# Merge of two branches: pooled branch first, landing tiles kept for the output weights, weighing ahead of the gate products

## The edit

The order of inputs and products becomes b, then a. The landing tiles are six tiles of a buffer that outlives the merge and one spare tile; once the inputs are split, four of them hold the w_mod columns (in place of a buffer of their own), and three take tiles of w_out. The other four w_out tiles are loaded when all weighing is done, the last in the project block. The router's weights are loaded in the merge. VectorE weighs block m before its gate products, and block 1 is weighed after the products of block 0. The modulation sums run on TensorE at the end of the merge. The project block computes its first tile k by k. The function `ahead` of the loads is as before: block m+1's weights, block m's gates, block m's w_mod columns.

```diff
-    STAGES = 3
+    STAGES = STAGE + 1
     MC = D // (KT // 2)
+    ORDER = list(range(KT, KA)) + list(range(KT))
+    PARTS = (("b", KT, KA), ("a", 0, KT))
...
+        ones = sb("ones", [P, P])
+        weighed = sb("weighed", [P, 2, D])
+        landing = [stage[:, i, :] for i in range(STAGE)] + [spare[:]]
+        w_mod = [stage[:, 2 * i:2 * i + 2, :].rearrange("p r (k n) -> p (r k) n", n=MC) for i in range(2)]
...
+            def load_part(m, slot, part):
+
+                at = m * P if isinstance(m, int) else sp.snap(m * P)
+                lo, hi, w = (0, KT, w_a) if part == "a" else (KT, KA, w_b)
+                if not (isinstance(m, int) and m < 2):
+                    sp.wait_ge(pool_w.sem, pool_w.after(m - 2, "head_a" if part == "b" else "tail_a"))
+                landed = s_first if isinstance(m, int) and m == 0 and part == "b" else s_w[slot]
+                sp.dma_start(w_raw[:, slot, lo:hi, :], w[:, :, bass.ds(at, P)]).then_inc(landed, 16)
+
             def load_block(m, slot):
-
-                at = m * P if isinstance(m, int) else sp.snap(m * P)
-                if not (isinstance(m, int) and m < 2):
-                    sp.wait_ge(pool_w.sem, pool_w.after(m - 2, "tail_b"))
-                sp.dma_start(w_raw[:, slot, 0:KT, :], w_a[:, :, bass.ds(at, P)]).then_inc(s_w[slot], 16)
-                sp.dma_start(w_raw[:, slot, KT:KA, :], w_b[:, :, bass.ds(at, P)]).then_inc(s_w[slot], 16)
+                load_part(m, slot, "b")
+                load_part(m, slot, "a")
...
-                    sp.dma_start(w_mod[:, slot], mod_columns[:, :, bass.ds(at, MC)]).then_inc(s_mod[slot], 16)
-
-            def load_input(k):
-                if k >= STAGES:
-                    sp.wait_ge(v_in, k - STAGES + 1)
+                    sp.dma_start(w_mod[slot], mod_columns[:, :, bass.ds(at, MC)]).then_inc(s_mod[slot], 16)
+
+            def load_input(i):
+                if i >= STAGES:
+                    sp.wait_ge(v_in, i - STAGES + 1)
+                k = ORDER[i]
                 src = dram["og"][k * P:(k + 1) * P, :] if k < KT else dram["yb"][(k - KT) * P:(k - KT + 1) * P, :]
-                sp.dma_start(landing[k % STAGES][:], src).then_inc(s_in[k % STAGES], 16)
-
-            load_block(0, 0)
-            for k in range(KA):
-                load_input(k)
-                if k == STAGES:
+                sp.dma_start(landing[i % STAGES], src).then_inc(s_in[i % STAGES], 16)
+
+            load_part(0, 0, "b")
+            for i in range(KA - KT):
+                load_input(i)
+            load_part(0, 0, "a")
+            for i in range(KA - KT, KA):
+                load_input(i)
+                if i == STAGES:
                     load_block(1, 1)
-            sp.wait_ge(pool_set, 2)
+            sp.wait_ge(pool_set, 3)
             sp.dma_start(gates[0:1, 0, :], dram["b_mod"][0:1, 2 * D:3 * D]).then_inc(s_bias, 16)
             sp.dma_start(gates[0:1, 1, :], dram["b_mod"][0:1, 5 * D:6 * D]).then_inc(s_bias, 16)
             load_gates(0)
+            sp.wait_ge(v_in, KA)
             load_modulation(0, 0)
+            for k in range(HELD):
+                sp.dma_start(landing[4 + k], w_out[:, k, :]).then_inc(s_in[4 + k], 16)
+            sp.dma_start(router[:], dram["w_router"].rearrange("a (k p) e -> p (a k) e", p=P)).then_inc(s_in[4], 16)
...
+            def split_block(m, i, landed):
+                for part, lo, hi in PARTS:
+                    if isinstance(m, int) and m == 0 and part == "b":
+                        pool.wait_ge(s_first, 16)
+                    else:
+                        pool.wait_ge(s_w[i], landed)
+                    pool.wait_ge(pe_m.sem, pe_m.after(m - 1, part))
+                    pool.tensor_tensor(w_head[:, lo:hi], w_raw[:, i, lo:hi], zero[:].unsqueeze(2).broadcast_to([P, hi - lo, P]),
+                                       ALU.add).then_inc(pool_w.sem, 1)
+                    pool.wait_ge(pool_w.sem, pool_w.after(m, "head_" + part))
+                    pool.tensor_tensor(w_tail[:, lo:hi], w_raw[:, i, lo:hi], w_head[:, lo:hi].bitcast(F32),
+                                       ALU.subtract).then_inc(pool_w.sem, 1)
...
+            split_block(0, 0, 16)
+            split_block(1, 1, 32)
+            with pool.Fori(1, KT // 2) as j:
                 for i in range(2):
-                    m = 2 * j + i
-                    pool.wait_ge(s_w[i], 32 * (j + 1))
-                    for part, lo, hi in (("a", 0, KT), ("b", KT, KA)):
-                        pool.wait_ge(pe_m.sem, pe_m.after(m - 1, part))
-                        pool.tensor_tensor(w_head[:, lo:hi], w_raw[:, i, lo:hi], zero[:].unsqueeze(2).broadcast_to([P, hi - lo, P]),
-                                           ALU.add).then_inc(pool_w.sem, 1)
-                        pool.wait_ge(pool_w.sem, pool_w.after(m, "head_" + part))
-                        pool.tensor_tensor(w_tail[:, lo:hi], w_raw[:, i, lo:hi], w_head[:, lo:hi].bitcast(F32),
-                                           ALU.subtract).then_inc(pool_w.sem, 1)
+                    split_block(2 * j + i, i, 32 * j + 16 * (i + 1))
...
+            pe.wait_ge(pool_set, 3)
+            pe.wait_ge(v_mod.sem, v_mod.after(KT - 1, f"r{KT - 1}"))
+            pe.wait_ge(v_m.sem, v_m.after(KT - 2, "sum"))
+            for g, ps in enumerate((ps_a[0], ps_b[0])):
+                for half in range(2):
+                    cols = slice(half * N512, (half + 1) * N512)
+                    last = pe.matmul(ps[:, cols], ones[:], gates[:, g, cols], start=True, stop=True)
+                last.then_inc(pe_sum, 1)
+            pe.wait_ge(v_m.sem, v_m.after(KT - 1, "gb"))
+            for m in range(2 * KT):
+                last = pe.matmul(ps_b[1][:, m:m + 1], weighed[:, m // KT, m % KT * P:(m % KT + 1) * P], ones[:, 0:1], start=True, stop=True)
+            last.then_inc(pe_sum, 1)
 
         @block.scalar
         def _(act):
-            for k in range(KA):
-                act.wait_ge(s_in[k % STAGES], 16 * (k // STAGES + 1))
-                act.activation(in_head[:, k, :], landing[k % STAGES][:], ACT.Copy).then_inc(act_in, 1)
+            for i, k in enumerate(ORDER):
+                act.wait_ge(s_in[i % STAGES], 16 * (i // STAGES + 1))
+                act.activation(in_head[:, k, :], landing[i % STAGES], ACT.Copy).then_inc(act_in, 1)
+            act.wait_ge(v_mod.sem, v_mod.after(KT - 1, f"r{KT - 1}"))
+            for k in range(HELD, STAGE + 1):
+                act.dma_start(landing[k - HELD], w_out[:, k, :]).then_inc(s_in[k - HELD], 16)
+            for g, ps in enumerate((ps_a[0], ps_b[0])):
+                act.wait_ge(pe_sum, g + 1)
+                act.activation(gates[:, g, :], ps[:], ACT.Copy)
...
+            def gated(m, i):
+                v.wait_ge(pe_m.sem, pe_m.after(m, "b"))
+                v.wait_ge(s_gate[1], 16 * (m + 1))
+                v.tensor_tensor(gate[:, 1, :], ps_b[i][:], gate[:, 1, :], ALU.mult).then_inc(v_m.sem, 1)
+                v.wait_ge(pe_m.sem, pe_m.after(m, "a"))
+                v.wait_ge(s_gate[0], 16 * (m + 1))
+                v.tensor_tensor(gate[:, 0, :], ps_a[i][:], gate[:, 0, :], ALU.mult).then_inc(v_m.sem, 1)
+                v.wait_ge(v_m.sem, v_m.after(m, "ga"))
+                v.tensor_tensor(y[:, bass.ds(m, 1), :].rearrange("p a t -> p (a t)"), gate[:, 0, :], gate[:, 1, :], ALU.add).then_inc(v_m.sem, 1)
+
+            gated(0, 0)
+            weigh(0, 0)
+            weigh(0, 1)
+            gated(1, 1)
+            with v.Fori(1, KT // 2) as j:
                 for i in range(2):
-                    m = 2 * j + i
-                    v.wait_ge(pe_m.sem, pe_m.after(m, "a"))
-                    v.wait_ge(s_gate[0], 16 * (m + 1))
-                    v.tensor_tensor(gate[:, 0, :], ps_a[i][:], gate[:, 0, :], ALU.mult).then_inc(v_m.sem, 1)
-                    v.wait_ge(pe_m.sem, pe_m.after(m, "b"))
-                    v.wait_ge(s_gate[1], 16 * (m + 1))
-                    v.tensor_tensor(gate[:, 1, :], ps_b[i][:], gate[:, 1, :], ALU.mult).then_inc(v_m.sem, 1)
-                    v.wait_ge(v_m.sem, v_m.after(m, "gb"))
-                    v.tensor_tensor(y[:, bass.ds(m, 1), :].rearrange("p a t -> p (a t)"), gate[:, 0, :], gate[:, 1, :], ALU.add).then_inc(v_m.sem, 1)
                     weigh(j, i)
+                    gated(2 * j + i, i)
+            bias = keep["cols"][:, 3 * KT:5 * KT].rearrange("p (g k) -> p g k", k=KT)
+            v.wait_ge(pe_sum, 3)
+            v.tensor_tensor(weighed[:, :, 0:KT], ps_b[1][:, 0:2 * KT].rearrange("p (g k) -> p g k", k=KT), bias, ALU.add).then_inc(v_mod.sem, 1)
+            v.wait_ge(v_mod.sem, v_mod.after(KT - 1, f"r{KT - 1}") + 1)
+            v.tensor_copy(keep["shift2"][:], weighed[:, 0, 0:KT]).then_inc(v_mod.sem, 1)
+            v.scalar_tensor_tensor(out=keep["scale2"][:], in0=weighed[:, 1, 0:KT], scalar=1.0, in1=keep["cols"][:, R_N2:R_N2 + KT],
+                                   op0=ALU.add, op1=ALU.mult).then_inc(v_mod.sem, 1)
...
```

(136 more changed lines are left out.)

## The computation

```python
y_a = o_gated @ w_a                                   # 1024 x 1024 by 1024 x 1024
y_b = pool_branch(z[..., P_OFF:GA_OFF], ...) @ w_b    # 1024 x 512 by 512 x 1024
y = sigmoid(z_ga) * y_a + sigmoid(z_gb) * y_b
new_hx = hx + g1x * (y @ w_out)
vx = modulate(rms_norm(new_hx, norm2_g), sh2x, sc2x)  # then router and experts
# sh1, sc1, g1, sh2, sc2, g2 = split(silu(c) @ w_mod + b_mod, 6)
```

## The kernel as it stood

| what | us |
|---|---|
| median of 3 runs | 1991.55 (1990.95 to 1995.58) |
| the profiled execution: its time | 1997.21 |
| its span | 1995.1 |
| TensorE busy | 1781.9 (89% of the span) |
| VectorE busy | 1309.2 (66%) |
| ScalarE busy | 755.8 (38%) |
| GpSimd busy | 655.9 (33%) |
| mean granted TensorE clock | 0.957 of full |

### Profiler output for the unedited kernel

One profiled execution on the slowest core, in us unless ns is written; L12 is line 12 of the kernel. 1 busy time (PEld: TensorE's weight loads), 2 busy tenths in 40 slices (PEclk: granted clock), 3 DMA queues, 4 the chain that ended last, 5 costly groups with the idle time before them and its releaser, 6 DMA issues. The chain is left out here.

```text
span 1995.1 us, 30600 instructions
## 1 busy us (share of the span) xinstructions
PE 1781.9 (89%) x11747; PEld 1475.1 (74%) x11747; DVE 1309.2 (66%) x1416; ACT 755.8 (38%) x915; POOL 655.9 (33%) x389
## 2 busy tenths in 40 slices
PE   5999999999999999999959979934899999999982
PEld 3788777878788787878747858833788787878872
DVE  5770036465564747465538874585899999999983
ACT  4110112223231323322220004441777777777762
POOL 2353342434251514334324410023042332423322
PEclk9999999999999999999989989966999999999996
DMA  8323310101010101111148753242999999999985
GB/s 301 108 84 105 104 43 22 42 25 50 26 42 21 47 16 47 30 33 50 41 147 270 241 197 124 103 185 69 386 379 380 391 374 391 384 382 389 376 311 200
DMA packets 172991, 345.02 MB, mean 173 GB/s; under 512 B 9128, under 2 KB 99981, under 8 KB 172815
## 3 DMA queue, kind: packets, MB, share of 16 engines
q1 hardware_dynamic: 160980, 304.39, 42.0%
q0 software_dynamic: 4608, 16.78, 3.3%
q10 hardware_dynamic: 7354, 23.19, 3.1%
HBM read 308.68 MB, written 35.65 MB: 173 GB/s over the span
## 5 line engine op out<-in xcount | busy, mean ns | idle before, releaser
L2085 DVE TENSOR_TENSOR e_w_tail<-e_w_raw,e_w_head 128x2048 fp32r<-128x2048 f32 x122 | 272.6, 2286 | 9.2 <-ACT e_w_head L1998 9.2
L1998 ACT ACTIVATE e_w_head<-e_w_raw 128x2048 fp32r<-128x2048 f32 x128 | 236.2, 1904 | 16.5 <-DMA e_w_raw<-in_w_e_gate 8.4
L86 PE MATMUL h_ps_z<-ux_head,h_w_head 128*128 128x512 f32 (+1 forms) x560 | 209.4, 374 | 0.0
L88 PE MATMUL h_ps_z<-ux_head,h_w_tail 128*128 128x512 f32 (+1 forms) x560 | 204.7, 366 | 0.0
L87 PE MATMUL h_ps_z<-ux_tail,h_w_head 128*128 128x512 f32 (+1 forms) x560 | 204.7, 366 | 0.0
L1907 POOL TENSOR_TENSOR e_settled<-e_zero_u 128x1 uint32<-128x1 uint32 x16 | 122.6, 7665 | 235.0 <-DVE e_rows L2124 235.0
L86 PE MATMUL h_ps_z<-ux_head,first_head 128*128 128x512 f32 (+1 forms) x352 | 135.4, 385 | 19.4 <-POOL h_w_tail L765 14.5
L2090 DVE TENSOR_TENSOR e_w_tail<-e_w_raw,e_w_head 128x2048 fp32r<-128x2048 f32 x64 | 143.7, 2288 | 8.2 <-ACT e_w_head L2004 8.2
L763 POOL TENSOR_TENSOR h_w_head<-h_w_raw,h_zeros 128x512 fp32r<-128x512 f32 x54 | 58.5, 1083 | 239.0 <-PE h_ps_z L88 235.2
L88 PE MATMUL h_ps_z<-ux_head,first_tail 128*128 128x512 f32 (+1 forms) x352 | 131.3, 373 | 0.0
L87 PE MATMUL h_ps_z<-ux_tail,first_head 128*128 128x512 f32 (+1 forms) x352 | 131.1, 373 | 0.0
(11 more groups left out here) (303 smaller groups left out, 4346.3 us busy)
## 6 DMA issues: line engine op xcount, KB each, us to landing
e_w_raw<-in_w_e_gate SPq DMA_DIRECT2D x64, 1024.0 KB, 9.9
e_w_raw<-in_w_e_up SPq DMA_DIRECT2D x64, 1024.0 KB, 7.3
e_w_raw<-in_w_e_down SPq DMA_DIRECT2D x64, 1024.0 KB, 7.1
m_w_mod<-in_w_mod SPq DMA_DIRECT2D x16, 1024.0 KB, 5.6
h_w_raw<-in_w_in SPq DMA_DIRECT2D x54, 256.0 KB, 2.9
first_raw<-in_w_in SPq DMA_DIRECT2D x36, 256.0 KB, 2.9
wmod<-in_w_mod SPq DMA_DIRECT2D x8, 1024.0 KB, 9.7
m_gate<-scr_gates SPq DMA_DIRECT2D x16, 512.0 KB, 4.4
```

The lines of the kernel that those rows point to most:

```text
L86: pe.matmul(out, w[0], x[0], start=start, stop=False)
L88: return pe.matmul(out, w[1], x[0], start=False, stop=stop)
L1998: act.activation(w_head[:, n % SPLIT], w_raw[:, n % RAW], ACT.Copy).then_inc(act_gu.sem, 1)
L2085: v.tensor_tensor(w_tail[:, n % SPLIT], w_raw[:, n % RAW], w_head[:, n % SPLIT].bitcast(F32), ALU.subtract).then_inc(v_gu.sem, 1)
```

## Timing with the edit

New time over old: 1.0204, so slower.

The changed kernel takes 2034.76 us (median of 4, 2032.09 to 2037.59), the kernel before 1993.57 us in 4 runs of the same kind. The ratio is 1.0204, 95% interval 1.0188 to 1.0219: 41 us slower.

What follows compares the result with a forecast made beforehand. TensorE bounded the merge at 16.3 us a block; now 20 us rounds would. Last sum near 1197, plus 9 and 16.5 us: first tile near 1222 against 1211, less 1.5 us: 9 us slower, 2000.5 us, range 1981 to 2014.

Steps and rivals of the forecast that it cites:

- The main cause: Merge: block m's columns, needed before its gate products, are issued behind gates awaiting block m-1's sum; 20 us a round.
- The shorter ends: Both ends of the merge: block 0 ends near 1050 instead of 1061; projection's first tile 16.5 us after its block starts.
- the size of a round: Merge, sum to sum: 10 us transfer, 2 landing, 4.1 row weighing, about 4 products and sum; 20 us.
- row weighing: VectorE's weighing of rows in each merge round, after the columns land: 4.1 us.
- the start of the circle: Merge: the sum of block 1 near 1078, from which six rounds end the last sum near 1197.
- The strongest way to the other side: Merge: columns land fast enough for 16.3 us rounds, last sum near 1168, about 1974 us; faster by over 0.3%: 0.23.

## Review

### Why the prediction had the right side and the wrong size

The forecast was 2000.5 us with a range of 1981 to 2014, slower than the kernel before. The kernel took 2034.76 us against 1993.57 before: 41 us slower, more than four times the 9 us foreseen.

**The main cause was named and holds.** The kernel is slower because it lost its loading ahead: VectorE weighs block m before its gate products, but the transfer queue asks for that block's 2 MB of w_mod columns behind its gates, which wait for the sum of block m-1. VectorE then waited 65.7 us in all for columns, where it had waited for none. With the columns issued ahead of the gates and nothing else altered, the wait was 4.5 us and the kernel took 1985.34 us, 0.9947 of the kernel before. With the weighing put back behind the products, and the rest of the change kept, it took 1988.47 us. With the weighing moved ahead as the only change to the kernel before, it took 2044.32 us.

**The shorter ends came, in sizes that differ a little.** Block 0 of the merge was foreseen to end near 1050 us instead of 1061; its last gate product starts at 1052.5, against 1061.2. From the last sum to the first tile of the projection, 25.5 us were foreseen (9 for the rest of the sums and the change of block, 16.5 for the tile). It took 24.4 us (1229.5 to 1253.95), against 35.8 before (1178.0 to 1213.8). The forecast had put the first tile before the change at 1211 us, 2.8 us too early, and so this gain too low.

**The step that failed is the size of a round**, the time from one sum to the next. It was taken as 10 us of transfer, 2 us to land, 4.1 us of row weighing and 4 us of products and sum: 20 us. The measured rounds, from the sum of block 1 at 1086.7 us to the last at 1229.5, are 23.8 us on the mean. Two terms were mis-sized. For the first, here is the row weighing of a middle block before the change:

```profile
1133.81 5.74 DVE L1381 SCALAR_TENSOR_TENSOR gate_rows<-m_w_mod,csil,gate_rows 128x256 f32 x8
```

- Row weighing was put at 4.1 us, its time in the last two blocks before the change, where GpSimd splits nothing. In the six blocks ahead of those it took 5.74 us. In the middle rounds of the changed kernel it took 9.1, 7.3, 7.3 and 5.7 us. Now the next weights land just as VectorE is weighing rows, and GpSimd splits them then. With the splits cut short and all transfers kept, row weighing took 4.2 us, a round 21.4, and the kernel 2019.62 us, 15 us less. That is 2.4 of the 4 us by which a round was too long.
- The other 1.5 us of a round: the weighing of the first 1 MB of columns was taken to be hidden beneath the transfer of the second. The first landed 8.8 to 11.1 us after the sum, 9.7 on the mean, its weighing took 3.9 us, and VectorE never waited for the second. So the path was column weighing and not the landing of the rows: 9.7 + 3.9 + 4.1 + 3.7 = 21.4 us.

Six rounds at 23.8 in place of 19.8 us are 24 us. **The second miss is the start of the circle**: the sum of block 1 was set near 1078 us, with no wait in front of it, and came at 1086.7:

```profile
1073.33 0.61 DVE L1428 TENSOR_SCALAR m_weighed<-stage,csil 128x256 f32<-128x256 f32 x1 [7.65 <-DMA stage<-in_w_mod]
...
1085.50 1.23 DVE L1447 TENSOR_TENSOR y<-m_gate 128x1024 f32<-128x1024 f32 x1
```

That is 9 us, and with the 24 us of the rounds it makes the 32.5 us by which the last sum came later than the 1197 foreseen. Block 1's columns go where block 0's lay, so they could be asked for only when those were weighed, at 1061.6 us. They were issued at 1064.55, behind three tiles of output weights, the router's and block 2's weights and the gates, and VectorE waited 7.65 us for them. What the output weights alone cost was not tried apart. In the kernel before with the weighing alone moved ahead, which loads neither output weights nor router there, the columns reached VectorE 8.1 us after their issue (1065.19 to 1073.25), here 8.8 us (1064.55 to 1073.33): by these two traces the early loads account for 0.7 us in flight and at most for the 2.9 us between 1061.6 and the issue.

The strongest way to the other side, rounds of 16.3 us and a time of 1974 us, needed columns asked for in time. Even then it did not come out: with them issued ahead VectorE sets the pace (48.07 of 50 us busy, 16.9 us a round), and the kernel took 1985.34 us. Its weighing then takes 13.3 us in a round in which GpSimd splits weights and 8.0 us in the last; that GpSimd is the reason here too is likely but was not tried.

### What to carry to other kernels

When work is moved ahead on an engine, follow its operands back to the queue that loads them: an in-order queue whose next issue waits for the old order turns a prefetch into a wait. Two places show it at once, an engine and the DMA busy by turns instead of together, and a wait of the same length in every round. In a circle, price every term in the state that the new order puts it in, also beside what another engine then does; a duration from a quiet round is a lower bound.

### What the runs showed of the hardware

GpSimd's operations on two operands hold up VectorE's operations on two SBUF operands. In the changed kernel's round from 1113 to 1138 us, GpSimd split weights while VectorE weighed rows:

```profile
1129.61 1.04 POOL L1350 TENSOR_TENSOR m_w_head<-m_w_raw,m_zero 128x512 fp32r<-128x512 f32 x1 [19.50 <-DMA m_w_raw<-in_w_a]
1130.73 1.36 POOL L1353 TENSOR_TENSOR m_w_tail<-m_w_raw,m_w_head 128x512 fp32r<-128x512 f32 x1
1133.02 2.14 POOL L1350 TENSOR_TENSOR m_w_head<-m_w_raw,m_zero 128x1024 fp32r<-128x1024 f32 x1 [0.93 <-PE m_ps_a L88]
```

Beside it are VectorE's eight row operations of the same round (the view of one tile: least, median and longest, in ns):

```profile
L1430 DVE SCALAR_TENSOR_TENSOR gate_rows<-stage,csil,gate_rows x8: 479/485/1994, 1128.1 to 1133.4; 128x256 f32 x8
```

Half of them take 485 ns or less, the longest 1994; the eight need 3.05 us more than with short splits, beside 4.54 us of GpSimd's work. With the splits cut short the longest was 568 ns.

Two more rows of the changed kernel bear on it. A VectorE multiplication with a single tensor operand in SBUF, 0.35 us in quiet rounds, took 2.48 us from 1055.51 on and ended at 1057.99, as a GpSimd operation ended at 1057.84. And the gate products, with one operand in PSUM, were not held up: 1.21 us at 1135.36 and at 1136.50, beside a GpSimd operation from 1135.23 to 1137.65.

The Trainium skill ("GPSIMD Engine Reference", section "Key points") says that GpSimd shares its SBUF interfaces with VectorE and contends with instructions that have two SBUF inputs; the traces here agree, with 7.30 against 4.25 us for the same eight instructions.
